# A hybrid decoder trunk on eight cores: the second layer's embedding gate by pairs of weight chunks, with tokens on rows to the output

## The chip, the cores and the metric

The kernel runs on all 8 cores of one Trainium2 chip (two dies: cores 0 to 3 and 4 to 7). Every core runs the same program on its own 64 tokens. The metric is device time in microseconds of the slowest core.

## The reference

Two layers over 512 tokens of 1024 features, in fp32. Layer 0 mixes with forgetting and stick-breaking attention, layer 1 with sliding-window attention; each then has a SwiGLU block and a gated embedding. The change concerns the end of layer 1 (`i` = 1), where `h` already holds mixer and SwiGLU:

```
gate = sigmoid(rmsnorm(h, norm_ple[i]) @ ple_w_gate[i])   # 1024 x 1024
h = h + gate * (p[i] @ ple_w_proj[i])                     # p: 256 features, w: 256 x 1024
return rmsnorm(h, norm_final)
```

`rmsnorm(x, g)` is `x * rsqrt(mean(x*x) + eps) * g`. The factor `rsqrt(...)` is one number for each token, so it may be applied after the product with `ple_w_gate`.

## The kernel before, in words

Each core keeps `h` with features on the 128 partitions and tokens along the columns: `h[128, KT = 8, KEPT = 192]`, where its own 64 tokens (`OWN`) are the last 64 columns. In layer 1 only these count after the keys and values. Weights come as chunks of 1 MB (`w_raw`, 128 x 2048 fp32), 101 in all, loaded by SyncE's DMA queue in the order of use through a ring of slots; a load waits for the use of the chunk that held its slot. Chunks 61 to 64 are the output projection of layer 1, 65 to 86 the gate and up products, 87 to 97 the down product, 98 to 101 `ple_w_gate`.

Products of layer 1 have the tokens as the stationary block (`x(kt)`, 128 x 64) and stream the weights. As 64 columns fill half of the array, `product_own` puts even kt in the left half (output rows 0 to 63) and odd kt in the right half (rows 64 to 127). The output has two partial sums with tokens on rows. ACT copies it to `y_nat` (`keep_nat`, L910), and `turn_own` (L1802) multiplies it with `two_eyes` (two stacked 64 x 64 identities), which adds the two halves and puts features back on the partitions. One chunk gives 256 features. Wide outputs of 512 columns are turned by `turn_wide` (L1708), two such matmuls for each 128 features.

The embedding's projection (`project_embedding`, chunk 60) is done in the gaps of the attention: two halves of 512 output columns, each with kt 0 on the left and kt 1 on the right. ACT copies both banks to `y_emb` (L938), `turn_embedding` turns it with 16 matmuls (32 instructions of L1708) after the first chunk of the output projection, and ACT copies the result to `emb1` (L951), features on partitions.

The end of layer 1, engine by engine: TensorE does chunks 98 to 101 one after the other (L1947), with the square sums of `h` (`square_sums(5)`: 8 fp32 matmuls with one column against `ones`, L1461) after the second, the turning of each chunk behind the next one, and `spread_factor(5)` (L1468). The factor of a norm goes this way: square sums on TensorE, DVE scales and adds eps (`mean`, L1006), GpSimd takes the power -0.5 (`factor`, L543), DVE multiplies the identity by it (`spread`, L1015), TensorE multiplies that with `ones`, so that the factor lies along the columns on every partition, and ACT copies it to `r_tok` (L694). DVE multiplies the turned gate with `r_tok` (L1393), ACT takes the sigmoid (L973), DVE multiplies with `emb1` (L1397), adds to `h` (L1399) and multiplies by the gains of the final norm (L1403), each for half of the features (four chunks of 128). ACT squares the new `h` (L983), `square_sums(6)` and `spread_factor(6)` follow, and DVE multiplies `xg` by the spread factor out of PSUM into `result` (L1412), from where SyncE stores two halves.

fp32 matmuls show in the trace as two instructions each. The order of the work on each engine is the order of its code; engines wait for each other through semaphores, all written out by hand. ACT loads the table of the sigmoid after it has copied the first gate chunk (L969).

Of the kernel before, what the change touches and what calls it, by code (L numbers as in the profile page):

```python
# [18 lines left out]
F32 = mybir.dt.float32  # L19
# [7 lines left out]
P = 128  # L27
# [96 lines left out]
def raw_slot(n):  # L124
    return RAW_SLOT[n]
# [15 lines left out]
def hybrid_trunk(nc, t):  # L141
# [3 lines left out]
    def at(name, shape, dt, kb):  # L145
        return nc.alloc_sbuf_tensor_at(name, shape, dt, offset=base + int(kb * KB))
# [43 lines left out]
    den = small[:, 96:104]  # L190

# [51 lines left out]
    result = at("result", [P, KT, OWN], F32, 111)  # L243
    x1 = at("x1", [P, KT, OWN], F32, 111)
    xp1 = at("xp1", [P, KT, OWN], F32, 113)
    xg = at("xg", [P, KT, OWN], F32, 115)
# [3 lines left out]
    y_emb = at("y_emb", [P, 2, 512], F32, 111)  # L250
    y_wide = at("y_wide", [P, 2, 512], F32, 64)
    ple1_t = at("ple1_t", [P, KT, OWN], F32, 68)
    emb1 = at("emb1", [P, KT, OWN], F32, C + 2.25)
# [14 lines left out]
    with ExitStack() as ctx:  # L268
        def sem(name):
            return ctx.enter_context(nc.semaphore(name))  # L270
# [70 lines left out]
        res_done = sem("res_done")  # L341

# [9 lines left out]
        V1_BANKS, EMB1_BANKS, T1_BANKS, O1_BANKS, DOWN_TURN_BANKS, WIDE_BANKS = [4, 7], [5, 6], [7, 1, 4, 7], [0, 2], [3, 2], 6  # L352
# [13 lines left out]
        def factor_tile(v):  # L366

            return (P, KB_) if v == 0 else (TILE, 2) if v < 3 else (P, 2) if v == 3 else (OWN, 1)
# [69 lines left out]
        def _(sp):  # L438
# [68 lines left out]
            for n in range(10, N_ALL):  # L507
                load(n)
            for half in range(2):
                sp.wait_ge(res_done, half + 1)  # L510
                sp.dma_start(t["out"][:, 4 * half:4 * half + 4, :], result[:, 4 * half:4 * half + 4, :]).then_inc(out_sem, 16)
# [155 lines left out]
        def _(act):  # L667
# [270 lines left out]
            act.activation(y_emb[:, :, :], ps[:, EMB1_BANKS[0]:EMB1_BANKS[1] + 1, :], ACT.Copy).then_inc(wide_kept, 1)  # L938
# [29 lines left out]
            keep_nat(K_GATE)  # L968
            act.preload_act_table_set("sigmoid_and_others")  # L969

            def embedding_gate1(k):
                act.wait_ge(pg_done[1], k + 1)
                act.activation(ple1_t[:, 4 * k:4 * k + 4, :], ple1_t[:, 4 * k:4 * k + 4, :], ACT.Sigmoid).then_inc(sig_done[1], 1)  # L973

            for c in range(1, KT // 2):
                keep_nat(K_GATE + c)
                if c == 2:
                    keep_factor(5)
                    embedding_gate1(0)
            embedding_gate1(1)  # L980
            for k in range(2):
                act.wait_ge(h_done, 5 * KT + 4 * k + 4)
                act.activation(sq1[:, 4 * k:4 * k + 4, :], h[:, 4 * k:4 * k + 4, OFF[1]:KEPT], ACT.Square).then_inc(sq_done, 1)  # L983

        @block.vector
        def _(dve):
# [31 lines left out]
            def factor(v):  # L1018
                mean(v)
                spread(v)  # L1020
# [364 lines left out]
            residual_own(5, xp1, DOWN_TURN_BANKS, [(wide_turned, 2), (wide_turned, 3)])  # L1385
            mean(5)
            spread(5)
            dve.wait_ge(r_bc_done, 6)
            dve.wait_ge(e_done[1], 1)
            r_four = r_tok[:, 0:OWN].rearrange("q (a n) -> q a n", a=1).broadcast_to([P, 4, OWN])  # L1390
            for k in range(2):
                dve.wait_ge(turned, K_GATE + 2 * k + 2)
                dve.tensor_tensor(ple1_t[:, 4 * k:4 * k + 4, :], ps[:, turn_bank(K_GATE + 2 * k), 0:4 * OWN].rearrange("q (m n) -> q m n", m=4),  # L1393
                                  r_four, ALU.mult).then_inc(pg_done[1], 1)
                ms = slice(4 * k, 4 * k + 4)
                dve.wait_ge(sig_done[1], k + 1)
                dve.tensor_tensor(ple1_t[:, ms, :], ple1_t[:, ms, :], emb1[:, ms, :], ALU.mult).then_inc(d_done[1], 1)  # L1397
                dve.wait_ge(d_done[1], k + 1)
                dve.tensor_tensor(h_own[:, ms, :], h_own[:, ms, :], ple1_t[:, ms, :], ALU.add).then_inc(h_done, KT // 2)  # L1399


                dve.wait_ge(h_done, 5 * KT + 4 * k + 4)
                dve.tensor_tensor(xg[:, ms, :], h_own[:, ms, :], gain(6, k), ALU.mult).then_inc(xg_done, 1)  # L1403


            factor(6)
            dve.wait_ge(r_bc_ready, 7)
            dve.wait_ge(xg_done, 6)
            for k in range(2):
                ms = slice(4 * k, 4 * k + 4)  # L1410
                r_spread = ps[:, SPREAD_BANK[6], 0:OWN].rearrange("q (a n) -> q a n", a=1).broadcast_to([P, 4, OWN])
                dve.tensor_tensor(result[:, ms, :], xg[:, ms, :], r_spread, ALU.mult).then_inc(res_done, 1)  # L1412

        @block.tensor
        def _(pe):
# [29 lines left out]
            def square_sums(v):  # L1445

                tile, n = factor_tile(v)
                bank = SSQ_BANK[v]
                if v < 4:

                    src = sq_win[:, 0, :] if v == 0 else sq_sum
                    pe.wait_ge(*((sq_win_sum, 7) if v == 0 else (sq_done, v)))
                    for b in range(n):
                        for r0 in (0, OWN) if v == 3 and b else (0,):
                            rows = OWN if v == 3 and b else tile
                            ins = pe.matmul(ps[r0:r0 + rows, bank, b:b + 1], src[:, b * tile:b * tile + rows], ones[:, 0:1], start=True, stop=True,
                                            skip_group_check=True)
                else:
                    for kt in range(KT):
                        pe.wait_ge(sq_done, 3 + 2 * (v - 4) + kt // 4 + 1)  # L1460
                        ins = pe.matmul(ps[0:tile, bank, 0:1], sq1[:, kt, :], ones[:, 0:1], start=kt == 0, stop=kt == KT - 1)  # L1461
                ins.then_inc(ssq_ready, 1)
# [365 lines left out]
            def project_embedding(half):  # L1828

                weights(N_EMB[1])  # L1830
                pe.wait_ge(p_in[1], 16)
                ins = product_own(EMB1_BANKS[half], N_EMB[1], lambda kt: kt * DM + half * 512, 512, lambda kt: ple_in[1][:, kt, :], range(2))
                if half:
                    ins.then_inc(e_ready[1], 1)
# [20 lines left out]

            def turn_embedding():
                pe.wait_ge(wide_kept, 1)
                for m in range(KT):
                    ins = turn_wide(1, y_emb, m, m * OWN)
                ins.then_inc(wide_turned, 1)  # L1860
# [42 lines left out]
            pe.wait_ge(e_done[1], 1)  # L1903
# [35 lines left out]
            for half in range(2):  # L1939
                pe.wait_ge(wide_kept, 2 + half)  # L1940
# [4 lines left out]
            for c in range(KT // 2):  # L1945
                ready = (lambda kt: (xg_done, 2 + kt // 4 + 1)) if c == 0 else None
                own(K_GATE + c, N_GATE[1] + c, lambda kt: xp1[:, kt, :], ready)  # L1947
                if c == 1:
                    square_sums(5)
                if c:  # L1950
                    turn_own(K_GATE + c - 1, ((c - 1) % 2) * 2 * OWN)
                if c == 2:
                    spread_factor(5)
            turn_own(K_GATE + KT // 2 - 1, 2 * OWN)
            square_sums(6)
            spread_factor(6)
# [12 lines left out]
def weight_stream(a):  # L1969
# [8 lines left out]
    for i in range(2):  # L1978
# [16 lines left out]
        parts.append(column_chunks(a["ple_w_gate"][i]))  # L1995
# [39 lines left out]
def build(nc, shapes):  # L2035
    t = {name: nc.dram_tensor(f"in_{name}", shape, dt, kind="ExternalInput").ap() for name, (shape, dt) in shapes.items()}
    t["out"] = nc.dram_tensor("out_0", (P, KT, OWN), F32, kind="ExternalOutput").ap()
    hybrid_trunk(nc, t)
# [27 lines left out]
```

## Time and profile before

| | |
|---|---|
| runs of the kernel | median 500.17 us of 3 (498.63 to 500.67) |
| the profiled execution | 501.33 us |
| its longest span (core 1) | 499.4 us |
| spans of the eight cores | 494.8 to 499.4 us |
| TensorE matmul busy | 483.4 us, 97% of the span |
| TensorE weight load busy | 418.7 us, 84% |
| DVE, ACT, GpSimd busy | 265.6, 244.0, 102.2 us |
| moved by DMA | 112.94 MB, mean 226 GB/s |

Times in the trace are microseconds from the start of a core's span. PE is TensorE's matmul, PEld its weight load, POOL is GpSimd, SPq is SyncE's queue; L1613 is line 1613 of the kernel. An "idle before" names how long an engine stood and what released it. The chain of waits is followed back from the last instruction, at each step to what released it. Matmuls are pipelined, so a group's busy time in the timeline overlaps with the next group's; the chain gives each its share alone.

### The profile page before, as it was taken

Reading aid. Unit: us, or ns where it says so; the run is one execution under the profiler, and the core shown is the slowest. Engines: PE = TensorE matmul, PEld = TensorE weight load, DVE = VectorE, ACT = ScalarE, POOL = GpSimd, SP = SyncE. Lnnn points to the kernel's source line nnn. Section 1 sums busy time; section 2 is a strip of 40 time slices with the busy share of each in tenths; the row PEclk is TensorE's granted clock in tenths of the full one; section 3 lists DMA queues with packets and bytes.
Section 4 is the critical chain, followed back from the end, with each engine's and each line's share of the span. In section 5 each row is a group of like instructions: output and inputs, shape, how many; then the busy total and the mean of one; then the engine's idle time right before and its main releaser. Section 6 shows DMA issues by size and latency. Waiting matters only on the chain.

```text
span 499.4 us, 8973 instructions; the slowest of 8 cores (494.8 to 499.4 us)
## 1 busy us (share of the span) xinstructions
PE 483.4 (97%) x3678; PEld 418.7 (84%) x3678; DVE 265.6 (53%) x429; ACT 244.0 (49%) x435; POOL 102.2 (20%) x134
## 2 busy tenths in 40 slices
PE   5999999999999999999999999999999999999994
PEld 5887888888898899899999999999997667776363
DVE  1846834658645727789998886553311721111013
ACT  1956828635435547965765665342432452222032
POOL 1041001010000006235445533002651000111000
PEclk9899999999999999999999999999999999999997
DMA  8974460600510419997777757679996999999960
GB/s 200 336 220 161 131 208 1 238 15 1 198 55 2 167 45 301 322 383 267 286 254 249 250 187 253 243 256 318 338 347 245 293 332 335 339 339 337 345 223 22
DMA packets 18088, 112.94 MB, mean 226 GB/s; under 512 B 2416, under 2 KB 3440, under 8 KB 4992
## 3 DMA queue, kind: packets, MB, share of 16 engines
q1 hardware_dynamic: 18048, 112.37, 66.4%
q8 instruction: 29, 0.48, 0.4%
q14 instruction: 11, 0.09, 0.1%
HBM read 112.08 MB, written 0.28 MB: 225 GB/s over the span
## 4 chain that ended last, share of the span: by engine, by line
PE 87%; issue 3%; POOL 3%; DVE 2%; DMA 2%; ACT 2%; SPq 0%; POOLq 0%; DVEq 0%; ACTq 0%
PE ps L1602 21%; PE ps L1613 15%; PE ps L1603 9%; PE ps L1769 4%; PE ps L1514 3%; PE ps L1430 3%; PE ps L1429 3%; PE ps L1431 3%; PE ps L1440 3%; PE ps L1491 2%; PE ps L1441 2%; PE ps L1442 2%; PE ps L1590 2%; DMA x_win<-in_x 2%; PE ps L1549 2%
## 5 line engine op out<-in xcount | busy, mean ns | idle before, releaser
L991 DVE TENSOR_TENSOR w_lo<-w_raw,w_hi 128x1024 fp32r<-128x1024 f32 x96 | 131.5, 1408 | 23.4 <-ACT w_hi L677 23.4
L677 ACT ACTIVATE w_hi<-w_raw 128x1024 fp32r<-128x1024 f32 x96 | 96.0, 1050 | 23.4 <-PE ps L1603 17.1
L1602 PE MATMUL ps<-x_two,w_hi 128*128 128x384 f32 x352 | 101.1, 360 | 1.1 <-DVE x_two L999 0.7
L1603 PE MATMUL ps<-x_two,w_lo 128*128 128x192 f32 x352 | 88.1, 250 | 0.0
L1602 PEld LDWEIGHTS ps<-x_two,w_hi 128*128 128x128 f32 x352 | 66.1, 188 | 2.1 <-DVE x_two L999 1.2
L1603 PEld LDWEIGHTS ps<-x_two,w_lo 128*128 128x128 f32 x352 | 67.2, 191 | 0.0
L1613 PE MATMUL ps<-w_raw,x 128*64 128x256 f32 x432 | 51.9, 381 | 0.2 <-DVE x L1354 0.2
L1602 PE MATMUL ps<-hid_two,w_hi 128*128 128x384 f32 x176 | 50.1, 359 | 0.0
L1603 PE MATMUL ps<-hid_two,w_lo 128*128 128x192 f32 x176 | 44.1, 250 | 0.0
L1613 PEld LDWEIGHTS ps<-w_raw,x 128*64 128x64 f32 x432 | 29.7, 137 | 11.6 <-DVE x L1354 0.6
L910 ACT ACTIVATE y_nat<-ps 128x256 f32<-128x256 f32 x34 | 13.0, 382 | 49.0 <-PE ps L1613 49.0
L616 POOL TENSOR_TENSOR g_buf<-g_buf,r_tok 128x384 f32<-128x384 f32 (+1 forms) x22 | 21.9, 994 | 67.7 <-ACT g_buf L961 37.1
L1603 PEld LDWEIGHTS ps<-hid_two,w_lo 128*128 128x128 f32 x176 | 33.6, 191 | 0.0
L1602 PEld LDWEIGHTS ps<-hid_two,w_hi 128*128 128x128 f32 x176 | 33.0, 188 | 0.0
L1440 PE MATMUL ps<-w_hi,xw 128*128 128x256 f32 x96 | 29.1, 303 | 0.0
L1441 PE MATMUL ps<-w_lo,xw 128*128 128x256 f32 x96 | 27.1, 283 | 0.0
L1442 PE MATMUL ps<-w_hi,xw 128*128 128x256 f32 x96 | 27.1, 283 | 0.0
L543 POOL TENSOR_TENSOR small<-small 64x1 f32<-64x1 f32 (+3 forms) x7 | 4.8, 685 | 104.8 <-DVE small L1006 104.8
L755 ACT ACTIVATE weight_t<-ps 128x768 f32<-128x768 f32 x16 | 12.9, 805 | 27.1 <-PE ps L1568 15.7
L1429 PE MATMUL ps<-xw,w_hi 128*128 128x512 f32 x64 | 25.7, 402 | 0.0
L1430 PE MATMUL ps<-xw,w_lo 128*128 128x512 f32 x64 | 25.0, 391 | 0.0
L1431 PE MATMUL ps<-xw,w_hi 128*128 128x512 f32 x64 | 24.9, 390 | 0.0
(233 smaller groups left out, 898.9 us busy)
## 6 DMA issues: line engine op xcount, KB each, us to landing
w_raw<-in_w SPq DMA_DIRECT2D x101, 1024.0 KB, 10.0
x_win<-in_x SPq DMA_DIRECT2D x4, 512.0 KB, 11.9
f_keys<-forget_cumsum SPq DMA_DIRECT2D x8, 256.0 KB, 6.1
w_first<-in_w_first SPq DMA_DIRECT2D x1, 1056.0 KB, 6.8
out<-result SPq DMA_DIRECT2D x2, 128.0 KB, 1.8
sb_mask_f<-in_sb_mask SPq DMA_DIRECT2D x1, 192.0 KB, 18.4
fox_mask_f<-in_fox_mask SPq DMA_DIRECT2D x1, 192.0 KB, 18.1
ple_in<-in_p SPq DMA_DIRECT2D x1, 192.0 KB, 12.4
```

Of the source, the lines that this page charges most:

```text
L616: pool.tensor_tensor(g[:, c % 2, :, :], g[:, c % 2, :, :], r_two, ALU.mult).then_inc(gr_done[i], 1)
L677: act.activation(w_hi[split_slot(n)][:, HALF_CHUNK[e]], w_raw[raw_slot(n)][:, HALF_CHUNK[e]], ACT.Copy).then_inc(w_hi_done, 1)
L991: ins = dve.tensor_tensor(w_lo[split_slot(n)][:, cs], w_raw[raw_slot(n)][:, cs], w_hi[split_slot(n)][:, cs].bitcast(F32), ALU.subtract)
L1429: pe.matmul(outp, wh, hi(kt), start=first and a == 0, stop=False, skip_group_check=True)
L1430: pe.matmul(outp, wl, hi(kt), start=False, stop=False, skip_group_check=True)
L1431: ins = pe.matmul(outp, wh, lo(kt), start=False, stop=last and a == len(kts) - 1, skip_group_check=True)
L1440: pe.matmul(outp, hi[:, kt, t0:t0 + width], wh, start=kt == 0, stop=False)
L1441: pe.matmul(outp, hi[:, kt, t0:t0 + width], wl, start=False, stop=False)
L1442: ins = pe.matmul(outp, lo[:, kt, t0:t0 + width], wh, start=False, stop=kt == KT - 1)
L1602: pe.matmul(outp, w_hi[split_slot(n)][:, c0:c0 + P], both.rearrange("q e n -> q (e n)"), start=first and a == 0, stop=False, skip_group_ch ...
L1603: ins = pe.matmul(outp[:, 0:KEPT], w_lo[split_slot(n)][:, c0:c0 + P], both[:, 0, :], start=False, stop=last and a == len(kts) - 1, skip_gr ...
L1613: ins = pe.matmul(ps[OWN * side:OWN * (side + 1), bank, 0:width], x(kt), w_raw[raw_slot(n)][:, c0:c0 + width], start=first and a < 2, stop ...
```

## The change

- The embedding's projection puts output columns 0 to 511 in the left half and 512 to 1023 in the right half, for both kt, in one bank. The result has tokens on rows (0 to 63: the first 512 features, 64 to 127: the last 512). ACT copies it to `emb1` at once; nothing is turned. TensorE waits for that copy after the first chunk of the output projection.
- The gate is done by two pairs of chunks. In a pair, one chunk streams through the left half and the other through the right half, both against the same stationary block. The host orders the four chunks 0, 2, 1, 3, so that left and right halves have the same layout as `emb1`. No chunk is copied or turned.
- Between the pairs stand the square sums, now for both halves (16 matmuls instead of 8), so that the factor is there for 128 rows, and a turning of `h` against the identity (8 matmuls with 128 columns) into one bank.
- ACT takes the sigmoid straight from the pair's bank with the factor as a per-row scale. DVE multiplies by `emb1`, adds the turned `h` and multiplies by `gain_end`, the final gains along the columns, a new input of 128 x 512 fp32, loaded ahead of chunk 98.
- ACT's Square sums its rows with the accumulator; the last square sums are 2 matmuls with one column against `two_eyes` for each half of the columns. The factor is applied from `r_col` for each row; there is no diagonal and no spread for the norms 5 and 6.
- The output is stored with tokens on rows, and the host puts the two halves of each token together.

```diff
             for n in range(10, N_ALL):
+                if n == N_ALL - 4:
+                    sp.wait_ge(pv1_ready, NKV)
+                    sp.dma_start(gain_end[:, :], t["gain_end"]).then_inc(gain_end_in, 16)
                 load(n)
...
             act.wait_ge(e_ready[1], 1)
-            act.activation(y_emb[:, :, :], ps[:, EMB1_BANKS[0]:EMB1_BANKS[1] + 1, :], ACT.Copy).then_inc(wide_kept, 1)
+            act.activation(emb1[:, :], ps[:, EMB1_BANK, :], ACT.Copy).then_inc(e_done[1], 1)
             act.preload_act_table_set("silu_and_others")
...
-                if c == 1:
-                    act.wait_ge(wide_turned, 1)
-                    act.activation(emb1[:, :, :], ps[:, 1, :].rearrange("q (m n) -> q m n", m=KT), ACT.Copy).then_inc(e_done[1], 1)
...
-            keep_nat(K_GATE)
             act.preload_act_table_set("sigmoid_and_others")
...
             for k in range(2):
-                act.wait_ge(h_done, 5 * KT + 4 * k + 4)
-                act.activation(sq1[:, 4 * k:4 * k + 4, :], h[:, 4 * k:4 * k + 4, OFF[1]:KEPT], ACT.Square).then_inc(sq_done, 1)
+                cols = slice(CW * k, CW * (k + 1))
+                act.wait_ge(pair_ready, k + 1)
+                act.wait_ge(r_done, 6)
+                act.activation(ple1_t[:, cols], ps[:, PAIR_BANKS[k], 0:CW], ACT.Sigmoid, scale=r_col[:, 20:21]).then_inc(sig_done[1], 1)
+                act.wait_ge(end_done, k + 1)
+                act.activation(sq_end[:, cols], h_end[:, cols], ACT.Square, accum_out=ssum_end[:, k:k + 1]).then_inc(sq_done, 1)
...
             mean(5)
-            spread(5)
...
             for k in range(2):
...
+                dve.tensor_tensor(ple1_t[:, cols], ple1_t[:, cols], emb1[:, cols], ALU.mult).then_inc(d_done[1], 1)
                 dve.wait_ge(d_done[1], k + 1)
+                dve.tensor_tensor(h_end[:, cols], ps[:, H_TURN_BANK, cols], ple1_t[:, cols], ALU.add).then_inc(end_done, 1)
+                dve.wait_ge(end_done, k + 1)
+                dve.tensor_tensor(xg[:, cols], h_end[:, cols], gain_end[:, cols], ALU.mult).then_inc(xg_done, 1)
+
+            mean(6)
             dve.wait_ge(xg_done, 6)
+            dve.wait_ge(r_done, 7)
             for k in range(2):
+                cols = slice(CW * k, CW * (k + 1))
+                dve.tensor_scalar(result[:, cols], xg[:, cols], r_col[:, 24:25], None, ALU.mult).then_inc(res_done, 1)
...
+                elif v < 6:
                     for kt in range(KT):
                         pe.wait_ge(sq_done, 3 + 2 * (v - 4) + kt // 4 + 1)
+                        for r0 in range(0, tile, OWN):
+                            ins = pe.matmul(ps[r0:r0 + OWN, bank, 0:1], sq1[:, kt, :], ones[:, 0:1], start=kt == 0, stop=kt == KT - 1,
+                                            skip_group_check=True)
+                else:
+                    for k in range(2):
+                        pe.wait_ge(sq_done, 3 + 2 * (v - 4) + k + 1)
+                        for r0 in (0, OWN):
+                            ins = pe.matmul(ps[r0:r0 + OWN, bank, 0:1], two_eyes[:, :], ssum_end[:, k:k + 1], start=k == 0, stop=k == 1,
+                                            skip_group_check=True)
...
+            def project_embedding(kt):
...
+                for side in range(2):
+                    c0 = kt * DM + side * 512
+                    ins = pe.matmul(ps[OWN * side:OWN * (side + 1), EMB1_BANK, :], ple_in[1][:, kt, :], w_raw[raw_slot(N_EMB[1])][:, c0:c0 + 512],
+                                    start=kt == 0, stop=kt == 1, skip_group_check=True)
...
                 if c == 0:
-                    turn_embedding()
+                    pe.wait_ge(e_done[1], 1)
...
+            def gate_pair(k):
+
+                left, right = N_GATE[1] + 2 * k, N_GATE[1] + 2 * k + 1
+                weights(left)
+                weights(right)
+                for kt in range(KT):
+                    if k == 0:
+                        pe.wait_ge(xg_done, 2 + kt // 4 + 1)
+                    for side, n in enumerate((left, right)):
+                        ins = pe.matmul(ps[OWN * side:OWN * (side + 1), PAIR_BANKS[k], 0:CW], xp1[:, kt, :], w_raw[raw_slot(n)][:, kt * CW:(kt + 1) * CW],
+                                        start=kt == 0, stop=kt == KT - 1, skip_group_check=True)
+                ins.then_inc(pair_ready, 1)
+
+            gate_pair(0)
+            square_sums(5)
+            pe.wait_ge(h_done, 5 * KT)
+            for m in range(KT // 2):
+                for side in range(2):
+                    ins = pe.matmul(ps[OWN * side:OWN * (side + 1), H_TURN_BANK, m * P:(m + 1) * P], h[:, 4 * side + m, OFF[1]:KEPT], ident[:, :],
+                                    start=True, stop=True, skip_group_check=True)
+            ins.then_inc(h_turned, 1)
+            gate_pair(1)
             square_sums(6)
-            spread_factor(6)
```

## Rows read from the trace of the kernel before

**Rows 1.** Spans and mean granted TensorE clock of the cores.

```profile
core 1: 499.4 us, clock 0.990
```

**Rows 2.** Chain of waits, core 1, 399 to 413 us: start, us, what.

```profile
403.13 0.44 PE ps L1884 x8
...
407.91 0.93 PE ps L1708 x32
408.84 1.73 PE ps L1613 x16
410.57 0.23 PE ps L1802 x8
```

**Rows 3.** Chain of waits, core 1, 480 to 500 us.

```profile
481.11 3.64 PE ps L1613 x32
484.75 0.82 PE ps L1461 x14
```

**Rows 4.** Timeline, core 1, from 480 us: start, us, engine, line, op, tiles, [idle before].

```profile
488.16 1.95 PE L1613 MATMUL ps<-w_raw,xp 128*64 128x256 f32 x16
...
491.55 0.42 ACT L973 ACTIVATE ple_t<-ple_t 128x256 f32<-128x256 f32 x1 [1.01 <-DVE ple_t L1393]
...
492.00 0.42 DVE L1397 TENSOR_TENSOR ple_t<-ple_t,emb 128x256 f32<-128x256 f32 x1 [0.48 <-ACT ple_t L973]
...
492.53 0.42 DVE L1399 TENSOR_TENSOR h<-h,ple_t 128x256 f32<-128x256 f32 x1
492.99 0.42 ACT L983 ACTIVATE sq<-h 128x256 f32<-128x256 f32 x1 [0.71 <-DVE h L1399]
...
493.46 1.01 PE L1461 MATMUL ps<-ones,sq 128*64 128x1 f32 x8 [0.50 <-ACT sq L983]
494.50 0.15 DVE L1006 TENSOR_SCALAR small<-ps 64x1 f32<-64x1 f32 x1 [1.09 <-PE ps L1461]
494.73 0.54 POOL L543 TENSOR_TENSOR small<-small 64x1 f32<-64x1 f32 x1 [8.29 <-DVE small L1006]
...
496.34 0.75 DVE L1412 TENSOR_TENSOR result<-xg,ps 128x256 f32<-128x256 f32 x2 [0.78 <-PE ps L1468]
```

**Rows 5.** Windows, core 1: length, busy PE, PEld, DVE, ACT, POOL, PEclk, DMA, GB/s.

```profile
490.12:493.20 3.08, 1.30 (x24) 0.94 (x20) 2.18 (x6) 1.32 (x4) 0.00 (x0) 0.98 0.00 0
493.20:496.34 3.14, 1.70 (x10) 1.43 (x10) 0.61 (x4) 0.20 (x1) 0.54 (x1) 0.50 0.00 0
```

**Rows 6.** Timeline, core 1, 384 to 424 us: ACT.

```profile
390.62 0.47 ACT L903 ACTIVATE v<-ps,small 128x256 f32<-128x256 f32 x1 [0.28 <-PE ps L1613]
...
395.57 0.42 ACT L920 ACTIVATE p<-ps,small 128x192 f32<-128x192 f32 x1 [4.48 <-DVE small L1314]
395.89 0.19 ACT L920 ACTIVATION_READ_ACCUMULATOR p<-ps,small 128x1 f32 x1
...
405.37 1.02 ACT L938 ACTIVATE y_emb<-ps 128x1024 f32<-128x1024 f32 x1
...
406.40 1.28 ACT L939 ACT_TABLE_LOAD   x1
```

**Rows 7.** Line L474, core 1: loads of chunks 99 to 101, and their landing.

```profile
L474 SPq DMA_DIRECT2D w_raw<-in_w x3: 328/992/1915, 448.3 to 452.2; - x3
...
DMA to landing us min/median/max: 30.7/31.8/32.2
```

**Rows 8.** Groups by line and shape, core 1: busy us, mean ns, idle before.

```profile
L543 POOL TENSOR_TENSOR small<-small 128x4 f32<-128x4 f32 x1 | 1.0, 1021 | 23.7 <-DVE small L1006 23.7
...
L1324 DVE TENSOR_SCALAR p<-p,small 128x192 f32<-128x192 f32 x8 | 2.2, 317 | 0.1
```

**Rows 9.** Core 2: line L474, loads of chunks 99 to 101; timeline at 478 us.

```profile
L474 SPq DMA_DIRECT2D w_raw<-in_w x3: 328/2756/3807, 445.7 to 451.5; - x3
...
DMA to landing us min/median/max: 31.1/32.0/32.5
...
478.52 0.65 PE L1613 MATMUL ps<-w_raw,xp 128*64 128x256 f32 x4 [0.37 <-DVE xp L1354]
```

More of the change, by code:

```diff
@@ L242, in hybrid_trunk @@
     x3 = at("x3", [P, KT, KEPT], F32, 121)
-    result = at("result", [P, KT, OWN], F32, 111)
+    result = at("result", [P, 512], F32, 111)
     x1 = at("x1", [P, KT, OWN], F32, 111)
     xp1 = at("xp1", [P, KT, OWN], F32, 113)
-    xg = at("xg", [P, KT, OWN], F32, 115)
+    xg = at("xg", [P, 512], F32, 115)
+    h_end = at("h_end", [P, 512], F32, 117)
+    sq_end = at("sq_end", [P, 512], F32, 119)
+    gain_end = at("gain_end", [P, 512], F32, 70)
     o1 = at("o1", [P, KT, OWN], F32, 117)
@@ L507, in _ @@
             for n in range(10, N_ALL):
+                if n == N_ALL - 4:
+                    sp.wait_ge(pv1_ready, NKV)
+                    sp.dma_start(gain_end[:, :], t["gain_end"]).then_inc(gain_end_in, 16)
                 load(n)
             for half in range(2):
+                cols = slice(CW * half, CW * (half + 1))
                 sp.wait_ge(res_done, half + 1)
-                sp.dma_start(t["out"][:, 4 * half:4 * half + 4, :], result[:, 4 * half:4 * half + 4, :]).then_inc(out_sem, 16)
+                sp.dma_start(t["out"][:, cols], result[:, cols]).then_inc(out_sem, 16)
             sp.wait_ge(out_sem, 32)
@@ L1384, in _ @@
             hidden1(FF2 - 1)
-            residual_own(5, xp1, DOWN_TURN_BANKS, [(wide_turned, 2), (wide_turned, 3)])
+            residual_own(5, xp1, DOWN_TURN_BANKS, [(wide_turned, 1), (wide_turned, 2)])
             mean(5)
-            spread(5)
-            dve.wait_ge(r_bc_done, 6)
-            dve.wait_ge(e_done[1], 1)
-            r_four = r_tok[:, 0:OWN].rearrange("q (a n) -> q a n", a=1).broadcast_to([P, 4, OWN])
             for k in range(2):
[L1392 to L1395, printed above, removed]
+                cols = slice(CW * k, CW * (k + 1))
@@ L1406, in _ @@
-            factor(6)
-            dve.wait_ge(r_bc_ready, 7)
+                if k == 0:
+                    dve.wait_ge(e_done[1], 1)
+                    dve.wait_ge(h_turned, 1)
+                    dve.wait_ge(gain_end_in, 16)
+                dve.tensor_tensor(ple1_t[:, cols], ple1_t[:, cols], emb1[:, cols], ALU.mult).then_inc(d_done[1], 1)
+                dve.wait_ge(d_done[1], k + 1)
+                dve.tensor_tensor(h_end[:, cols], ps[:, H_TURN_BANK, cols], ple1_t[:, cols], ALU.add).then_inc(end_done, 1)
@@ L1939, in _ @@
             for half in range(2):
-                pe.wait_ge(wide_kept, 2 + half)
+                pe.wait_ge(wide_kept, 1 + half)
                 for m in range(4 * half, 4 * half + 4):
@@ L1943, in _ @@
                 ins.then_inc(wide_turned, 1)
[L1945 to L1954, printed above, removed]
+            def gate_pair(k):
[3 more added lines that the diff above has]
+                for kt in range(KT):
+                    if k == 0:
+                        pe.wait_ge(xg_done, 2 + kt // 4 + 1)
[12 more added lines that the diff above has]
+            gate_pair(1)
             square_sums(6)
-            spread_factor(6)
 def column_chunks(w):
@@ L2049 @@
               "gains": np.ascontiguousarray(np.concatenate([g.reshape(KT, P) for g in norms]).T),
+              "gain_end": np.ascontiguousarray(np.repeat(a["norm_final"].reshape(2, 512), OWN, axis=0)),
               "inv_freq": np.tile(freq.astype(np.float32), NKV).reshape(P, 1),
@@ L2063 @@
     r = run_bass_kernel_spmd(nc, [{f"in_{name}": m for name, m in one.items()} for one in maps], core_ids=list(range(NCORES)))
-    out = [r.results[core]["out_0"].transpose(2, 1, 0).reshape(OWN, DM) for core in range(NCORES)]
+    out = [r.results[core]["out_0"].reshape(2, OWN, 512).transpose(1, 0, 2).reshape(OWN, DM) for core in range(NCORES)]
     return np.concatenate(out).reshape(a["x"].shape)
```

46 lines of the change are left out of this document (12 added, 34 removed).

## The prediction

> **What bounds the kernel now.** I read the cores first, because the time is that of the slowest. Core 1 has the longest span, 499.4 us [rows 1], and the rows below are its own where no other core is named. The profiled execution took 501.33 us, so 1.9 us lie around the span; the median of the runs shown is 500.17 us, 1.16 us less. I work out a difference inside the profiled execution and take it from the median.
>
> The chain of waits comes next. Through the second layer it is one line of TensorE work: a 256-column chunk product takes 1.73 us, its turning 0.23 us [rows 2], and then the next chunk comes. Whatever leaves TensorE there moves all that follows. After the down projection the chain passes DVE once and returns to the gate products at 481.11 us [rows 3]. The last of them ends at 488.16 + 1.95 = 490.11 us [rows 4]. From there to the first half of the result, 496.34 us, no engine limits the time: it is a string of short instructions that wait for each other [rows 4]. The output's DMA then takes the remaining 3.06 us. TensorE's granted clock is 0.98 of full from 490.12 to 493.20 us, after that engine went from back-to-back products to single bursts, and 0.50 (1.2 GHz) after it [rows 5].
>
> **Part 1, the embedding projection.** Its products keep their number: four of 512 columns, as two pairs side by side. What goes is the turning of the projected embedding, 32 instructions of L1708 which take 0.93 us on the chain [rows 2]. ACT's two evictions (1.02 us and a 512-column one) become one of 512 columns. That work lies beside TensorE. The new wait of TensorE for e_done after the first output chunk needs ACT to have copied the bank; the old, wider copy started at 405.37 and the table load behind it at 406.40 us [rows 6], while the chunk's product ends at 407.91 us [rows 2], so I cost the wait at nothing. Were that cover gone, it would cost the eviction itself, at most 1 us. The next chunk's turning needs the first chunk's copy behind the table load (406.40 + 1.28 = 407.68 us [rows 6], earlier after the change), which is also before its turn comes. All of the 0.93 us is thus on the path: **−0.93 us**.
>
> **Part 2, the gate products.** A pair is 16 products of 256 columns, left and right half in turn. Chunks before also alternate halves, by even and odd kt, so two chunks cost the same, 2 × 1.73 = 3.46 us, if the halves still overlap. The trace shows a group where both halves hold the same stationary block and stream different columns, as the pair will: L1884, 8 instructions of 128 columns in 0.44 us [rows 2]. Four fp32 products in 0.44 us is 0.11 each, while one 256-column product of a chunk, alternating too, takes 1.73/8 = 0.22 us, twice that for twice the columns. The overlap therefore holds.
>
> Between the pairs stand the square sums and the turning of h. The sums go from 16 to 32 one-column instructions. Bound above: the present rate, 0.82/14 = 0.059 us each [rows 3], all in one half, gives 1.88 us. Bound below: L1708 alternates halves with 64-column blocks at 0.93/32 = 0.029 us [rows 2], giving 0.93 us. I take the lower, since the added twin is in the other half, as there. The turning of h is 16 instructions of 128 columns: 16 × 0.44/8 = 0.88 us. After the change the stretch is 3.46 + 0.93 + 0.88 + 3.46 + 0.22 (the end of the last product, 1.95 − 1.73) = 8.95 us. Before it is 490.11 − 481.11 = 9.00 us; it held four products, 16 square sums, two turnings and the spreading matmul. **−0.05 us**, up to +0.90 with the upper bound.
>
> On the TensorE page "TensorE: Matmul & The Clock Gate" (section "Wait — 56ns, not 53.3ns?") the Trainium skill says that without hardware decode the sequencer spends about 62 ns on every MATMUL, whatever it does. By that figure the 32 sums would take 1.98 us, an estimate from that page, and not 0.93.
>
> Weight chunks: a pair needs two chunks at once. SyncE issued chunk 99 at 448.3 us and it landed 30.7 us later, at 479.0; chunk 101 was issued at 452.2 and landed 32.2 later, at 484.4 [rows 7]. With 30 us from issue to landing the stream is full, so what leaves TensorE doesn't bring them earlier, and the new load of gain_end (256 KB) stands ahead of the last four. From 99 to 101 is 5.4 us for 2 MB, so 256 KB take about 0.7 us. Chunk 99 is there at 479.7 and needed at 481.11 − 0.93 = 480.18; chunk 101 at 485.1 and needed at 480.18 + 3.46 + 0.93 + 0.88 = 485.45. Slack 0.5 and 0.35 us: no cost, but thin. gain_end's own wait is long past when SyncE comes to it, and its issue lies ahead of a queue 30 us deep.
>
> **Part 3, the tail.** The first half of the columns runs under the second pair. On the path, from the end of the last product (gaps as between the same engines in [rows 4, 6]): 0.05 + Sigmoid out of PSUM with a per-row scale, 0.47 as L903; 0.03 + multiply 0.42; 0.11 + add 0.42; 0.04 + Square 0.42 and its accumulator read, which starts 0.32 into a 192-column activation and takes 0.19 [rows 6], together 0.52; 0.05 + four one-column instructions instead of 8; 0.03 + mean 0.15; 0.08 + power on POOL. Eight such instructions took 1.01 us, mostly at the low clock [rows 4]. Four cost between 0.25 us (half of it at twice the clock) and all of 1.01 (if latency alone sets it). I take 0.55, half the row and a little for the last one's latency. The power took 0.54 us on 64 × 1 [rows 4] and 1.02 on 128 × 4 [rows 8]; 128 × 1 lies between 0.54 and 0.70 (the step is 0.16 for each column beyond the first), and I take 0.56, near the row with one column. Then 0.04 to the scaling. Sum: 0.52 + 0.45 + 0.53 + 0.56 + 0.60 + 0.18 + 0.64 + 0.04 = 3.52 us against 496.34 − 490.11 = 6.23. Gone are the last chunk's copy and turning, the separate multiply by the spread factor, 12 square sums, the diagonal and the spread. **−2.71 us** (−3.0 to −2.1).
>
> **Part 4, the output.** Two multiplies with a PSUM operand took 0.75 us [rows 4]; a TENSOR_SCALAR on 192 columns took 0.317 [rows 8]. For 256 columns, two take some 0.64. The output keeps its rows of 1 KB: **−0.10 us**.
>
> Sum: −0.93 − 0.05 − 2.71 − 0.10 = **−3.8 us**: 497.5 for the profiled execution, 496.4 against the median. About 0.5% (2.5 us) is what a measurement of this kernel can tell from no change.
>
> **Rivals.** *The stream takes back the embedding's gain.* On core 2 chunk 99 was issued at 445.7 and landed 32.0 later [rows 9]; with 0.7 us more it is there at 478.4, but wanted at 478.52 − 0.93 = 477.6. If the slowest core is in that position, it waits some 0.9 us: 497.3. For: slack of 0.5 us or less on core 1, and a stream that other cores share. Against: cores that end late got their chunks early enough in this execution. Chance 0.20.
>
> *Small matmuls cost one issue time each, whichever half they are in.* The sums take 1.88 us, 0.95 more than I take, and 16 × 0.059 = 0.94 for the turning of h is 0.06 more: +1.0 us, 497.4. For: 0.059 us per square sum. Against: 0.029 for L1708. The Trainium skill's page "TensorE: Matmul & The Clock Gate" (same section) speaks for this rival; the trace disagrees with its 62 ns at L1708. Chance 0.06.
>
> *Slower: the halves of a pair don't run together*, as both want the same block of xp1 while they stream from two slots. Each pair then takes 16 × 0.43 (one product of a chunk's pair takes 1.73/4) = 6.9 us and the turning of h doubles: +7.8 − 3.8 = +4.0 us, 504.2 against the median. It decides from half of the overlap lost (3.8 of 7.8 us). For: no chunk product before shares its stationary block with the other half. Against: L1884, which does. Chance 0.03.
>
> *The change doesn't do what it says at the embedding*: the bank's eviction or a later wait takes the 0.93 us back: 497.3. Against: the times in Part 1. Chance 0.06. The forecast has 0.62, and 0.03 is left for what I don't see.
>
> **Numbers.** The forecast's own bounds are −4.4 to −2.8 us, 495.8 to 497.4; the two milder rivals reach to 498 and a median of few runs moves by half a microsecond, so the range is 495.3 to 498.6. Faster by over 0.5% means under 497.67: nearly all of the forecast's 0.62 (0.56) and about half of the mild rivals (0.16): 0.72. Slower: 0.03. The rest, 0.25, is no difference.
>
> **What would show it.** Right: no L1708 on the embedding and output chunks 1.73 us apart there; each pair in 3.5 us; 32 square sums in 0.9 to 1.0 us; from the end of the second pair to the first result 3.5 us; 3 us at the end. Wrong: a wait of TensorE for a weight chunk's DMA ahead of a pair; a pair of 7 us; sums at 0.059 us each; an ACT or POOL step longer than its row.

## The result and the profile after

The changed kernel takes 495.72 us (median of 12 runs), the kernel before 500.21 us: the ratio is 0.9911 with a 95% interval of 0.9891 to 0.9930. 4.5 us were saved where 3.8 were forecast, inside the range. Two of the 12 runs of each kernel were in a slower state of the chip, 3 to 4% longer, and the ratio compares the other ten. The profiled execution took 494.15 us. Its slowest core was core 5, with a span of 492.1 us; the spans of all eight lie between 491.5 and 492.1 us.

The chain of waits of the changed kernel on core 5 (start, us, what) answers to [rows 2, 3]; first its part in the output projection:

```profile
402.38 0.66 PE ps L1883 x8
403.04 3.45 PE ps L1615 x32
406.49 0.23 PE ps L1804 x8
406.72 1.73 PE ps L1615 x16
```

L1615 is the old L1613, L1804 the old L1802. The two first chunks of the output projection now follow each other as one piece of 3.45 us; the 0.93 us of turning between them [rows 2] are gone. Then its part at the gate:

```profile
476.95 3.64 PE ps L1952 x32
480.59 0.93 PE ps L1456 x30
...
489.13 0.35 DVE result L1406
```

L1952 is the pair's product: 32 instructions in 3.64 us, as two chunks took before [rows 3]. L1456 are the square sums of norm 5, twice as many and 0.03 us each. The timeline of the tail, on the same core:

```profile
482.23 3.65 PE L1952 MATMUL ps<-w_raw,xp 128*64 128x256 f32 x32
...
485.92 0.47 ACT L982 ACTIVATE ple_t<-ps,small 128x256 f32<-128x256 f32 x1 [1.56 <-PE ps L1952]
486.43 0.42 DVE L1395 TENSOR_TENSOR ple_t<-ple_t,emb 128x256 f32<-128x256 f32 x1 [2.15 <-ACT ple_t L982]
486.88 0.42 DVE L1397 TENSOR_TENSOR h_end<-ps,ple_t 128x256 f32<-128x256 f32 x1
487.34 0.42 ACT L984 ACTIVATE sq_end<-h_end 128x256 f32<-128x256 f32 x1 [0.95 <-DVE h_end L1397]
...
487.67 0.19 ACT L984 ACTIVATION_READ_ACCUMULATOR sq_end<-h_end 128x1 f32 x1
...
487.90 0.28 PE L1462 MATMUL ps<-small,two_eyes 128*64 128x1 f32 x4 [1.96 <-ACT sq_end L984]
488.23 0.16 DVE L1007 TENSOR_SCALAR small<-ps 128x1 f32<-128x1 f32 x1 [0.47 <-PE ps L1462]
488.47 0.55 POOL L554 TENSOR_TENSOR small<-small 128x1 f32<-128x1 f32 x1 [6.14 <-DVE small L1007]
489.13 0.62 DVE L1406 TENSOR_SCALAR result<-xg,small 128x256 f32<-128x256 f32 x2 [0.74 <-POOL small L554]
489.51 0.82 SPq L522 DMA_DIRECT2D out<-result  x2
```

Each instruction waits for the one above it, as in [rows 4], but there are eight steps from the end of the last product (482.23 + 3.65 = 485.88) to the first scaled half, in 3.25 us. Windows of the same core show TensorE's clock there (length, busy time of the engines, PEclk, DMA share, GB/s):

```profile
485.88:487.90 2.02, 0.06 (x4) 0.00 (x0) 1.27 (x3) 0.98 (x3) 0.00 (x0) 1.00 0.00 0
487.90:488.20 0.30, 0.28 (x4) 0.20 (x4) 0.00 (x0) 0.00 (x0) 0.00 (x0) 1.00 0.00 0
488.20:489.13 0.93, 0.00 (x0) 0.00 (x0) 0.16 (x1) 0.00 (x0) 0.55 (x1) 0.70 0.03 9
```

The last square sums run at the granted clock of 1.00; it falls to 0.50 (1.2 GHz) only behind them. On cores 0 to 3 they ran at 0.81, and the tail there was 3.27 us. Before, the last eight of core 1 stood in the stretch at 0.50 [rows 4, 5] and took 1.01 us. On core 7 of the same execution the clock was still 1.00 (timeline, then the window around it):

```profile
489.26 0.63 PE L1461 MATMUL ps<-ones,sq 128*64 128x1 f32 x8 [0.50 <-ACT sq L983]
489.10:490.00 0.90, 0.63 (x8) 0.54 (x8) 0.19 (x2) 0.11 (x1) 0.00 (x0) 1.00 0.00 0
```

The same eight took 0.63 us there, so the clock alone makes 0.38 us of difference, as much as the tails of the two cores differ by (5.84 and 6.22 us).

I compare kernels by four stretches, whose ends every trace has. "Path" is from the first product of layer 1's output projection (402 to 406 us) to the first gate product, "gate" from there to the end of the last gate product, "tail" from there to the start of the first scaling, "out" from there to the end of the span. Path and gate are the same within 0.01 us on all cores before, and on all after, but for one (core 2 before, whose gate is 9.22), while whole spans differ by microseconds. The tail before goes from 5.84 to 6.23 us by core, and "out" after from 2.98 to 3.19. Core 1 before, core 5 after; for the experiments the core named.

| kernel | path | gate | tail | out | sum |
|---|---|---|---|---|---|
| before (core 1) | 75.10 | 9.00 | 6.22 | 3.07 | 93.39 |
| after (core 5) | 74.08 | 8.93 | 3.25 | 3.01 | 89.28 |
| forecast, from core 1 | 74.17 | 8.95 | 3.52 | 2.96 | 89.60 |
| embedding not turned, alone (core 2) | 74.08 | 9.00 | 5.84 | 3.06 | 91.98 |
| both chunks in one half (core 1) | 74.08 | 15.80 | 3.25 | 3.00 | 96.14 |
| square sums half by half (core 1) | 74.08 | 9.62 | 3.27 | 3.00 | 89.98 |
| 1 MB more in the stream (core 6) | 74.76 | 12.52 | 3.25 | 3.04 | 93.57 |
| gain_end last (core 5) | 74.08 | 8.93 | 3.25 | 3.01 | 89.27 |
| h turned in two halves (core 1) | 74.08 | 8.50 | 3.25 | 3.00 | 88.83 |
| second half stored by ACT (core 1) | 74.08 | 8.93 | 3.25 | 4.40 | 90.67 |
| h's squares by ACT (core 1) | 74.08 | 8.12 | 3.74 | 3.00 | 88.94 |
| two halves and one store (core 1) | 74.08 | 8.50 | 3.25 | 3.29 | 89.12 |
| early squares, one store (core 1) | 74.08 | 8.12 | 3.24 | 3.07 | 88.51 |

So the change took 1.02 + 0.07 + 2.97 + 0.06 = 4.1 us off core 1's chain. On the cores of before whose clock fell later the tail was 5.84 us (core 7), and there the change is worth 3.7 us. The mean sum of the eight cores went from 93.2 to 89.3 us, 3.9 us less. The tail, the largest part, has no experiment of its own: that its time went with the steps left out is read from the two timelines.

The two profiled spans differ by 7.3 us, though. The other 3.1 us lie in the first 15 us of the program. Timeline of the kernel before, TensorE, core 7:

```profile
9.52 7.80 PE L1514 MATMUL ps<-w_first,x_win 128*128 128x264 f32 x34
```

and core 1:

```profile
12.32 5.01 PE L1514 MATMUL ps<-w_first,x_win 128*128 128x264 f32 x15 [3.28 <-DMA x_win<-in_x]
```

Core 1 waits 3.28 us for its first inputs and begins this group 2.8 us behind core 7. The window behind that wait, on core 1:

```profile
12.30:15.10 2.80, 2.78 (x7) 2.19 (x8) 1.69 (x3) 2.80 (x5) 0.00 (x0) 0.50 1.00 334
```

Its granted clock is 0.50 for 2.8 us, where core 7 had 1.00, and by 15 us it is 4.2 us behind. Position by position its TensorE instructions are still 4.2 us behind at 480 us: TensorE has no slack in which a late start could be made up. In the changed kernel's profile all cores started alike (first output product at 402.0 to 402.9 us; before, 401.8 to 406.0). The change doesn't touch that part.

### The profile page after: what moved, and what is told of

Its sections match the earlier page's. It is cut to its first block, busy times and chain, and to the rows that moved or that the text cites. A ratio compares the mean times of both kernels' runs of the same rounds, so it can differ in the third digit from the quotient of the medians.

```text
span 492.1 us, 8872 instructions; the slowest of 8 cores (491.5 to 492.1 us)
## 1 busy us (share of the span) xinstructions
PE 479.6 (97%) x3634; PEld 415.9 (84%) x3634; DVE 264.0 (54%) x425; ACT 241.9 (49%) x431; POOL 101.8 (21%) x134
## 4 chain that ended last, share of the span: by engine, by line
PE 87%; POOL 3%; issue 3%; DVE 2%; ACT 2%; DMA 2%; SPq 0%; POOLq 0%; DVEq 0%; ACTq 0%
PE ps L1604 21%; PE ps L1615 15%; PE ps L1605 9%; PE ps L1771 4%; PE ps L1516 3%; PE ps L1423 3%; PE ps L1424 3%; PE ps L1425 3%; PE ps L1434 3%; PE ps L1493 3%; PE ps L1435 2%; PE ps L1436 2%; PE ps L1592 2%; DMA x_win<-in_x 2%; PE ps L1551 2%
## 5 line engine op out<-in xcount | busy, mean ns | idle before, releaser
L1615 PE MATMUL ps<-w_raw,x 128*64 128x256 f32 x432 | 51.9, 381 | 0.2 <-DVE x L1355 0.2
L1615 PEld LDWEIGHTS ps<-w_raw,x 128*64 128x64 f32 x432 | 29.6, 137 | 11.7 <-DVE x L1355 0.6
L921 ACT ACTIVATE y_nat<-ps 128x256 f32<-128x256 f32 x30 | 11.5, 384 | 44.4 <-PE ps L1615 44.4
L554 POOL TENSOR_TENSOR small<-small 96x2 f32<-96x2 f32 (+4 forms) x7 | 4.8, 688 | 98.7 <-DVE small L1007 98.7
```

Source lines behind the costliest of these rows:

```text
L1615: ins = pe.matmul(ps[OWN * side:OWN * (side + 1), bank, 0:width], x(kt), w_raw[raw_slot(n)][:, c0:c0 + width], start=first and a < 2, stop ...
```

## The experiments

**1. The embedding's turning alone.** The kernel before, without it; the embedding's columns stand in the wrong order in the output.

```diff
-            act.activation(y_emb[:, :, :], ps[:, EMB1_BANKS[0]:EMB1_BANKS[1] + 1, :], ACT.Copy).then_inc(wide_kept, 1)
+            act.activation(emb1[:, :, :], ps[:, EMB1_BANKS[0], :].rearrange("q (m n) -> q m n", m=KT), ACT.Copy).then_inc(e_done[1], 1)
...
                 if c == 0:
-                    turn_embedding()
+                    pe.wait_ge(e_done[1], 1)
...
-            pe.wait_ge(e_done[1], 1)
             turn_own(K_FFN - 1, 2 * OWN)
```

> The kernel before, with the turning of the projected embedding left out alone (ACT copies one bank straight to emb1, so the embedding's values stand in the wrong order). Read between two points that both traces have, the first output product of layer 1 and the first gate product (75.1 us apart before, 74.1 in the changed kernel). My theory, all of L1708's 0.93 us is on TensorE's path: 74.1 to 74.2 us. Rival, something else of the change gave this second its time, or the wait for the copy takes it back: 74.6 to 75.1 us.

The path was 74.08 us on seven cores and 74.09 on the eighth, to 0.01 us that of the changed kernel. The chain of waits shows the two chunks joined:

```profile
403.54 3.45 PE ps L1610 x32
```

So this part alone is worth 1.02 us and nothing took it back. 0.93 are the turning; the other 0.09 appear at the end of the output projection, where the chain before had 0.14 us between ACT's copy and the last turning and now has 0.04. An extra wait instruction of TensorE stood at that place before; that it cost the 0.1 us is argued, not shown.

**2. Do the halves overlap?** The changed kernel with both chunks of a pair in the left half. The right half's rows of the gate keep what stood in the bank.

```diff
-                        ins = pe.matmul(ps[OWN * side:OWN * (side + 1), PAIR_BANKS[k], 0:CW], xp1[:, kt, :], ...
+                        ins = pe.matmul(ps[0:OWN, PAIR_BANKS[k], CW * side:CW * (side + 1)], xp1[:, kt, :], ...
```

> The changed kernel with both chunks of a pair in the left half of the array, in two stretches of columns of the same bank (the right half's rows keep old values). My theory, the two halves overlap fully in the changed kernel although they hold the same stationary block: each pair goes from 3.5 to 6.9 us and the whole is about 6.9 us longer, some 502.5 us. Rival, the halves overlapped only in part: the whole is longer by clearly less than 6 us.

The gate stretch grew by 15.80 − 8.93 = 6.87 us on every core, and the whole took 502.87 us, ratio to before 1.0046 (1.0025 to 1.0066). The chain on the slowest core (6):

```profile
479.94 6.72 PE ps L1952 x31
```

against 3.64 for 32 in the changed kernel. The same stationary block in both halves costs no overlap. The rival that ended slower than before is refuted, and its price for the two pairs was right, 2 × (6.9 − 3.46) = 6.9 us: without the overlap the kernel is slower than before.

**3. What makes a one-column matmul cheap?** The same 32 square-sum instructions, the left half's first and then the right's.

```diff
-                    for kt in range(KT):
-                        pe.wait_ge(sq_done, 3 + 2 * (v - 4) + kt // 4 + 1)
-                        for r0 in range(0, tile, OWN):
+                    for r0 in range(0, tile, OWN):
+                        for kt in range(KT):
+                            pe.wait_ge(sq_done, 3 + 2 * (v - 4) + kt // 4 + 1)
```

> The changed kernel with the 32 square-sum instructions of norm 5 in another order: all of the left half first, then all of the right. If alternating halves is what makes them 0.03 us each: 0.058 each, 1.87 us instead of 0.93, and the gate stretch grows from 8.93 to 9.87 us. If it is the number of instructions or the one-column shape that sets it: no change, 0.93 us.

```profile
480.29 1.59 PE L1456 MATMUL ps<-ones,sq 128*64 128x1 f32 x29
```

29 of them take 1.59 us in the timeline of core 1, 0.055 each, against 32 in 1.08 us before the order was changed. The gate stretch grew by 0.69 us, not 0.94: the timeline shows the last three, of the right half, among the turning's first, in the left. So the alternation is what halves their cost, and the rival's fixed time of 0.058 us for each instruction is refuted. The Trainium skill gives about 62 ns for every MATMUL when hardware decode is off ("TensorE: Matmul & The Clock Gate", "Wait — 56ns, not 53.3ns?"). The trace's instructions took half of that, 0.93/30 = 0.031 us each. But two of them are one matmul of the program, which so takes 0.062 us; whether a time of that size for each matmul is what is left once the halves alternate, no run here tells.

**4. How much slack has the stream?** 1 MB more ahead of chunk 98, and the reverse, gain_end behind chunk 101.

```diff
                     sp.wait_ge(pv1_ready, NKV)
+                    sp.wait_ge(q1_done, 1)
                     sp.dma_start(gain_end[:, :], t["gain_end"]).then_inc(gain_end_in, 16)
+                    sp.dma_start(extra[:, :], t["w"][0]).then_inc(extra_in, 16)
```

> The changed kernel with 1 MB more in the stream ahead of chunk 98 (into memory nothing reads). In the changed kernel chunk 101 lands at 481.3 on the slowest core and is used at 482.2 us. My theory, the stream was full and the slack under 1 us: chunks 98 to 101 land about 3 us later and TensorE waits some 2 us ahead of the second pair (or part of it ahead of the first), the whole is about 2 us longer. Rival, the stream has room of its own (the core's queue was idle or loads could come earlier): no wait, no longer.

The added wait moved gain_end's own issue by 0.06 us only. Ratio to before 0.9951 (0.9933 to 0.9970), so 2.0 us more than the changed kernel's. The cores differ widely: core 7 didn't wait at all (89.34 us in sum), core 6 waited twice (93.57). Its timeline:

```profile
478.03 3.67 PE L1956 MATMUL ps<-w_raw,xp 128*64 128x256 f32 x32 [1.05 <-DVE xp L1359]
481.51 1.08 PE L1460 MATMUL ps<-ones,sq 128*64 128x1 f32 x32
482.41 1.28 PE L1965 MATMUL ps<-ident,h 128*64 128x128 f32 x16
485.31 1.55 PE L1956 MATMUL ps<-w_raw,xp 128*64 128x256 f32 x6 [1.63 <-DMA w_raw<-in_w]
```

The first wait is named after DVE, which had long been done when the pair began: the usual one is 0.37 us, and the rest is chunk 99, which landed 0.09 us before the pair began. The second is plain.

```diff
             for n in range(10, N_ALL):
-                if n == N_ALL - 4:
-                    sp.wait_ge(pv1_ready, NKV)
-                    sp.dma_start(gain_end[:, :], t["gain_end"]).then_inc(gain_end_in, 16)
                 load(n)
+            sp.wait_ge(pv1_ready, NKV)
+            sp.dma_start(gain_end[:, :], t["gain_end"]).then_inc(gain_end_in, 16)
```

> The changed kernel with gain_end loaded behind chunk 101 instead of ahead of chunk 98. Chunks 98 to 101 land 0.7 to 0.8 us earlier against the first output product; since TensorE waited for none of them, the stretch from the first output product to the end keeps its 89.3 us (within 0.1), unless DVE waits for gain_end, which lands at about the time chunk 101 did. If the stream was what limited the gate pairs, the stretch is shorter by up to 0.7 us.

The sum stayed 89.27 us on cores 4 and 5 alone, and the forecast of 0.1 us held on these two only. On core 0 it was 89.70, because TensorE stood for 0.4 us inside the turning of h with no wait that the profile names; that is unexplained. The other five had 89.42 to 89.48: cores 3 and 6 a gate of 9.11 us, cores 1, 2 and 7 an end of 3.15 to 3.18 us, with no cause named either; a last stretch of 3.19 us also stands on core 0 of the changed kernel. DVE didn't wait for gain_end: on core 0 it landed at 482.0 us and was first used at 483.9. No core got faster. In the changed kernel itself path and gate were 74.08 and 8.93 us on all eight cores, so that the 256 KB ahead of the gate chunks made none wait; 1 MB more costs 2 us.

**5. Shortening the gate stretch.** Half of h's turning behind the second pair:

```diff
-            for m in range(KT // 2):
...
+            turn_h(0)
             gate_pair(1)
+            turn_h(1)
```

> The changed kernel with the turning of h in two halves, the second one behind the second pair, in a bank of its own. 8 of its 16 instructions (0.44 us) leave the stretch between the pairs and run beside ACT's sigmoid and DVE's multiply: the last pair ends 0.44 us earlier and the stretch from the first output product to the end is 88.9 us instead of 89.3. Rival, DVE's add now waits for the turned half: less than 0.2 us gained.

8.50 us on six cores, 0.43 less, and the tail kept its 3.25: 88.83 us in sum. The turning runs under ACT's sigmoid. The other two, cores 0 and 2, waited for chunk 101 and had 8.66 and 8.83 us. Next, the squares from the turned h:

```diff
+            act.wait_ge(h_turned, 1)
+            act.activation(sq_end[:, :], ps[:, H_TURN_BANK, :], ACT.Square, accum_out=ssum_h).then_inc(sq_done, 2)
...
+                    if k == 1 and kt == 2:
+                        sums_of_turned_h()
```

> The changed kernel with the square sums of norm 5 taken from the turned h: ACT squares the bank with its accumulator and TensorE needs 4 one-column instructions inside the second pair instead of 32 between the pairs. TensorE's path loses 0.93 and gains 0.12 us: the gate stretch goes from 8.93 to 8.1 us. The first pair's sigmoid starts later (about 1.4 us after now), still before the second pair ends. So about 88.5 us from the first output product to the end instead of 89.3. Rival, the first half's work on ACT and DVE is not done when the second pair ends, or TensorE waits for ACT's sum inside the pair: 89.0 us or more.

The gate stretch came out as forecast, 8.12 us, but the tail grew to 3.74. ACT on core 1:

```profile
488.40 0.42 ACT L985 ACTIVATE sq_end<-h_end 128x256 f32<-128x256 f32 x1 [0.95 <-DVE h_end L1398]
...
488.72 0.18 ACT L985 ACTIVATION_READ_ACCUMULATOR sq_end<-h_end 128x1 f32 x1
488.81 0.45 ACT L983 ACTIVATE ple_t<-ps,small 128x256 f32<-128x256 f32 x1
```

The second sigmoid (488.81) stands in ACT's order behind the first half's Square, which is late because the factor is. The second pair had ended at 488.27. The rival took 0.49 of the 0.81 us; 88.94 remained, and three cores waited for chunk 101 as well (gate 8.40 to 9.19 us). The forecast of 88.5 missed.

**6. Shortening the end.** The second half scaled by ACT and stored from its queue:

```diff
+            act.activation(result[:, CW:2 * CW], xg[:, CW:2 * CW], ACT.Copy, scale=r_col[:, 24:25]).then_inc(res_act, 1)
+            act.wait_ge(res_act, 1)
+            act.dma_start(t["out"][:, CW:2 * CW], result[:, CW:2 * CW]).then_inc(out_act, 16)
```

> The changed kernel with the second half of the result scaled by ACT beside DVE, and stored from ACT's queue. From DVE's first scaling to the end it takes 2.97 us now, of which 0.41 is the distance between the two issues. If the later issue sets the end: 2.6 us. If the end is set by the transfer's own latency and the first store already ends as late, or ACT's issue costs more than SyncE's: 2.9 us or more.

It got worse by 1.3 to 1.6 us on all cores. Timeline, core 1:

```profile
488.75 0.34 SPq L520 DMA_DIRECT2D out<-result  x1
489.19 1.74 ACTq L988 DMA_DIRECT2D out<-result  x1
```

The issue alone takes 1.74 us from ACT's queue (1.6 to 1.9 over the eight cores), against 0.34 from SyncE's. The forecast of 2.6 us missed by this: ACT's issue cost more, as the rival had it. With one store from SyncE and the turning in two halves:

> The changed kernel with the second half of the turning of h behind the second pair (8.50 us of gate stretch, as measured alone), the second half of the result scaled by ACT beside DVE, and one store of both halves from SyncE. From DVE's first scaling to the end some 2.75 us instead of 3.0, since the last issue comes 0.25 us earlier. First output product to end: 88.6 us, against 89.3; the time 0.15% under the changed kernel, too little for the rounds to tell. If a store of 2 KB rows takes longer than two of 1 KB: 3.0 us or more at the end.

The end took 3.27 to 3.29 us on seven cores, 3.45 on the eighth, instead of the 2.75 that I had forecast, so that 0.3 of the 0.43 us were lost again. Two things add up: ACT's scaling began 0.26 us behind DVE's there, for a reason that stays open, and the one store of 2 KB rows took 2.0 to 2.2 us from issue to landing, where the second store of 1 KB rows took 1.8 to 2.0 in the changed kernel. Ratio 0.9922 (0.9897 to 0.9947).

**7. Together.** h turned and its sums inside the first pair, gain_end last, one store:

```diff
+                    if k == 0 and kt == 1:
+                        turn_h()
+                    if k == 0 and kt == 5:
+                        sums_of_turned_h()
```

> The changed kernel with h turned inside the first pair, its squares summed by ACT from the turned bank, their 4 matmuls late in the first pair, gain_end at the end of the stream, and one store as above. The factor is there when the first pair ends, so the first half's work is done in time: gate stretch 8.1 to 8.2 us, then 3.25 us, then 2.75 us: 88.2 us from the first output product to the end on cores that don't wait for chunks. Chunk 101 is now wanted 0.8 us earlier, at about when it lands, so that some cores wait up to a microsecond for it: on those 89.2 us. If that happens on the slowest core, the gain over the changed kernel is nothing.

Ratio to before 0.9880 (0.9855 to 0.9905); the changed kernel itself, on the same chip:

> The changed kernel once more, beside the two below on one chip. From the first output product to the end 89.3 us on each core again; the time 0.7 to 1.1% under the kernel before. If the part of the gain that the chain does not account for (4.45 us measured against 3.9 from the chains of the same cores) is chance in the first 12 us, this ratio may come out anywhere from 0.989 to 0.994; if the change had a further effect, it stays near 0.991 with the first output product earlier than before the change by the same amount on all cores.

It gave 0.9911 (0.9886 to 0.9937), with 89.25 to 89.37 us in sum on its cores. The intervals overlap, but the stretches don't: 88.44 to 88.53 us with the early squares, 0.8 us less. The chain on core 1:

```profile
476.36 1.08 PE ps L1966 x8
477.44 0.87 PE ps L1947 x16
478.32 1.70 PE ps L1966 x16
480.01 0.11 PE ps L1954 x2
```

The 32 square sums (0.93 us) became four, of 0.11 us on the chain, and the tail stayed 3.24 us. No core waited for a chunk in this execution, though chunk 101 was wanted 0.8 us earlier. The forecast of 88.2 us missed by 0.3, all of it at the end: ACT's scaling was in time here and the issue came 0.2 us earlier, but the store of 2 KB rows took that back (3.0 to 3.1 us where I had 2.75). One store is thus worth nothing, and the 0.8 us come from the squares alone. This version has the shortest sum of the set.

## Why the prediction was right

*Embedding.* Forecast −0.93, measured −1.02, alone (experiment 1) as in the change. The stream didn't take it back: chunk 99 landed 2.6 us ahead of its use on core 5, chunk 101 0.9 us, more than the 0.5 and 0.35 us that I had worked out. One step of that was wrong. I had held that the stream is full and that what leaves TensorE brings no load earlier. Chunk 99's load on core 5, and its landing:

```profile
L481 SPq DMA_DIRECT2D w_raw<-in_w x2: 2106/3073/4040, 444.1 to 448.2; - x2
...
DMA to landing us min/median/max: 30.2/30.2/30.2
```

Counted from the first output product, it was issued at 42.28 us on every core before, and at 41.26 on every core of the changed kernel and of experiment 1, just the 1.02 us that TensorE had won; in experiment 1 the loads of chunks 98 and 100 came earlier by as much. A load waits for the use of its slot, so it moves with TensorE. Only with gain_end ahead were chunks 100 and 101 issued later, by up to 2.4 us against experiment 1. Over the eight cores of the changed kernel the slack for chunk 101 is 0.7 to 3.1 us: thin on some, as forecast, and experiment 4 shows that the rival's mechanism is real when more is loaded.

*Gate stretch.* Forecast 8.95, measured 8.93 us. The overlap (experiment 2), the cost of an alternating one-column instruction (experiment 3) and the turning of h (0.43 for half of it, forecast 0.44; experiment 5) hold one by one.

*Tail.* Forecast 3.52, measured 3.25. The term that was too large is the last four square-sum instructions: they took 0.28 us where I took 0.55. I had assumed the clock of [rows 5]; the tail before them is now shorter, and they run before the clock falls. The bound of 0.25 had allowed it. Three smaller misses cancel, which is luck: the gap ahead of DVE's add was 0.03 us, not 0.11, while the mean came to 0.21 us with its gap, not 0.18, and the gap ahead of the scaling was 0.11, not 0.04. The other steps kept their rows to 0.01 us.

*Output.* Forecast −0.10, measured −0.06. The two scalings did shorten from 0.75 to 0.62 us, but it is the second store's issue, 0.4 us behind the first, that ends last.

*The sum.* 4.1 us on the chain of core 1 against 3.8, the miss mostly the clock term. The measured 4.5 us is 0.4 more than that chain accounts for, and 0.6 more than the mean of the cores, 3.9. The bounds of the four terms add up to −4.1 to −2.2 us, and not to the −4.4 to −2.8 that the prediction states, so that 4.5 us lies in the stated range only by what was put on beyond its terms. Where the excess sits can be read from the spans beside the second measurement, which gave 0.9911 again: the median span of all cores was 495.85 us before (80 spans) and 491.90 us after (48), 3.95 less, just what the chains account for. Less the sums of 93.2 and 89.3, the typical core reaches its first output product at the same time, 402.6 us. Only the slowest core of an execution gained more (median 498.65 to 493.60 us): it started less late. Whether that is chance or something in the change isn't shown.

## What to carry to other kernels

When one engine's chain has no slack, compare two kernels between points that both have, core by core: the stretches of TensorE work repeat to hundredths where whole times scatter by microseconds. If an output has its tokens on rows anyway, keep them there: a per-row factor rides on an instruction that is there in any case (the sigmoid took 0.47 us with it, out of PSUM, and 0.42 without, from SBUF), so that the diagonal and the spreading matmul go, and the accumulator of an activation does most of the square sums. Half-array matmuls should alternate sides even when they have one column; before an item is pulled forward on one engine, check the order of the engine that follows, as ACT's in experiment 5; and before calling a stream of loads full, look whether their issues move with the engine that frees the slots.

## What the runs showed of the hardware

A DMA issue from ACT's queue at the end of the program took 1.74 us (experiment 6, core 1), where SyncE's took 0.34 us for the other half of the output, as large. A core's lateness of 4.2 us at 15 us, 2.8 of it from the landing of its first inputs and the rest from a granted clock of 0.50 behind that wait, was still there to 0.1 us at 480 us. And the clock's fall moves the tail of one and the same code: 5.84 us on core 7 and 6.22 on core 1 of one execution, where eight square sums took 0.63 and 1.01 us.
